# A third of layer 1's modulation vector computed by TensorE matmuls in place of VectorE dot products

## The diff under test

Group 2 of layer 1 (parts 4 and 5: the FFN's scale and gate) is taken from the dots and computed in eight `modk` pieces on TensorE. Pieces 0 and 1 stand just before layer 1's `wout`, pieces 2 to 7 between the sums of squares of the tail behind it, and `mturn` stands in that tail behind `late(6)`, ahead of the FFN's normalisation. Group 1 (parts 2 and 3) stays as 16 dots, all in the mixer, spread over the projections 4 to 15; the eight dots in the FFN are gone. Pieces 2 to 5 land in memory that holds the FFN's hidden values later on, and the loads of pieces 2 to 7 are issued together on the queue, right before the first weight chunk of layer 1's FFN. The bytes read stay the same.

```diff
--- before.py
+++ after.py
@@ -43,9 +43,9 @@
 
 GROUPS, MW = 3, 2048
 DOTS = {0: dict([(x, 3) for x in range(4, 6)] + [(x, 2) for x in range(6, 19)]),
-        1: dict([(x, 2) for x in range(4, 13)] + [(x, 1) for x in range(13, 19)])}
-FFN_DOTS = {("ffn_in", 0): 3, ("ffn_out", 0): 3, ("ffn_in", 1): 2}
+        1: dict([(x, 2) for x in range(4, 8)] + [(x, 1) for x in range(8, 16)])}
 SLOTS = 3
+DOT_GROUPS = {0: (1, 2), 1: (1,)}
 X_PIECES = 2
 
 PB, PG, PCW, PCB, PGN, PCOLS = 0, 48, 80, 86, 88, 92
@@ -196,6 +196,7 @@
                 late(2 + i)
                 steps("sq", 0, ((0,), (1, 2), (3, 4), (5, 6, 7))[i])
                 if more:
+                    modk(1, 2, ((2, 3), (4, 5), (6,), (7,))[i])
                     if i < 3:
                         ahead(1 + i)
                 if i < 3:
@@ -204,6 +205,7 @@
             if more:
                 order.append(("rstd",) + nxt + (0,))
                 late(6)
+                order.append(("mturn", 1, 2))
                 steps("nrm", 0, range(3))
                 late(7)
                 take(6)
@@ -229,7 +231,7 @@
 
     for L in range(DEPTH):
         z, t, s, d = list(range(TT_ALL)), list(range(6)), list(range(12)), list(range(12))
-        m = list(range(2 * KT, 6 * KT))
+        m = [16 * g + i for g in DOT_GROUPS[L] for i in range(16)]
         for x, (name, j, _) in enumerate(W_IN):
             order.append(("proj", L, x))
             if 1 <= x <= 3:
@@ -245,7 +247,7 @@
             for _ in range(DOTS[L].get(x, 0)):
                 order.append(("dot", L, m.pop(0)))
             if x == max(DOTS[L]):
-                order.extend(("mcoef", L, i) for i in range(2, 5 if L else 6))
+                order.extend(("mcoef", L, g) for g in DOT_GROUPS[L])
         while d:
             if s:
                 order.append(("suffix", L, s.pop(0)))
@@ -270,29 +272,16 @@
             if a == 0:
                 order.append(("fold", L))
         order.append(("msq", L, tiles[-1]))
-        if L == 0:
-            modk(1, 0, (0, 1))
+        modk(1, 2 * L, (0, 1))
         order.append(("wout", L))
         tail(L, 0)
         first = 0
-
-        def dots(kind, b):
-
-            for _ in range(FFN_DOTS.get((kind, b), 0)):
-                order.append(("dot", 1, m.pop(0)))
-                if not m:
-                    order.append(("mcoef", 1, 5))
-
         for b, nb in enumerate(BLOCKS):
             if normal_pairs(L, b):
                 order.append(("ffn_in", L, b, first))
-                if L:
-                    dots("ffn_in", b)
             if L == 0:
                 order.append(("fast", L, b))
             order.append(("ffn_out", L, b))
-            if L:
-                dots("ffn_out", b)
             first += nb
         tail(L, 1)
     return order
@@ -486,10 +475,21 @@
     return n - 2 * RING if n - RING in KEPT else n - RING
 
 
+def apart(p):
+
+    return PIECES[p][:3] == ("modk", 1, 2) and 2 <= PIECES[p][3] < 6
+
+
 def piece_before(p):
 
+    if apart(p):
+        return PLAN.n0[("wout", 1)] + KT
+    if PIECES[p][:3] == ("modk", 1, 2) and PIECES[p][3] >= 6:
+        return PLAN.n0[("wout", 1)] + KT
     if PIECES[p][1:3] == (1, 0) and PIECES[p][3] < 2:
         return PLAN.n0[("proj", 0, 19)] + RAW + RING - 1
+    if PIECES[p][1:3] == (1, 2) and PIECES[p][3] < 2:
+        return PLAN.n0[("proj", 1, 17)] + RAW + RING - 1
     if PIECES[p][1:] == (1, 0, 7):
         return PLAN.n0[("late", 0, 0, 0)] + 11
     return PLAN.n0[PIECES[p - 2]] + RAW + RING - 1
@@ -570,6 +570,12 @@
             with hidden:
                 g_hi = sb("g_hi", [P, 8, TOK], F32R, stack=hidden)
                 g_lo = sb("g_lo", [P, 8, TOK], F32R, stack=hidden)
+            piece_place = ExitStack()
+            with piece_place:
+                two_low = sb("two_low", [P, 2, MW], stack=piece_place)
+                sb("before_two_high", [P, 8 * TOK - 2 * MW], stack=piece_place)
+                two_high = sb("two_high", [P, 2, MW], stack=piece_place)
+            piece_apart = [t[:, j, :] for t in (two_low, two_high) for j in range(2)]
             with norm:
                 sb("before_rstd", [P, 7, TOK], stack=norm)
                 rstd = sb("rstd", [P, TOK], stack=norm)
@@ -621,6 +627,7 @@
 
 
         first_in = [sem(f"first_in{j}") for j in range(KT - 2)]
+        apart_in = [sem(f"apart_in{j}") for j in range(4)]
         mod_in, mod_used = [sem(f"mod_in{j}") for j in range(2)], sem("mod_used")
         vec_in, vec_silu = sem("vec_in"), sem("vec_silu")
         tile_in, tile_used = [sem(f"tile_in{j}") for j in range(SLOTS)], sem("tile_used")
@@ -757,13 +764,17 @@
 
         def piece_at(p):
 
+            if apart(p):
+                return piece_apart[PIECES[p][3] - 2]
             return raw0[:, p - 2, :] if 2 <= p < KT else mraw[:, p % 2, :]
 
         def piece_in(p):
 
+            if apart(p):
+                return apart_in[PIECES[p][3] - 2], 16
             if 2 <= p < KT:
                 return first_in[p - 2], 16
-            return mod_in[p % 2], 16 * (1 + sum(1 for q in range(p % 2, p, 2) if not 2 <= q < KT))
+            return mod_in[p % 2], 16 * (1 + sum(1 for q in range(p % 2, p, 2) if not apart(q) and not 2 <= q < KT))
 
         def o_at(b, h):
             pr, hp = divmod(h, 2)
@@ -870,9 +881,11 @@
             sp.dma_start(one_d[:, :], wide[:, 256:384]).then_inc(one_in, 16)
 
             def piece(p):
-                if p >= KT:
-                    sp.wait_ge(tile_used, L0_TILES)
-                    sp.wait_ge(mod_used, max(q for q in range(p) if q % 2 == p % 2 and not 2 <= q < KT) + 1)
+                if apart(p):
+                    sp.wait_ge(ylo_ready, 6 + len(tiles_of(1)))
+                elif p >= KT:
+                    sp.wait_ge(tile_used, L0_TILES if PIECES[p][2] == 0 else len(TILES))
+                    sp.wait_ge(mod_used, max(q for q in range(p) if q % 2 == p % 2 and not apart(q) and not 2 <= q < KT) + 1)
                 sp.dma_start(piece_at(p), modw[p]).then_inc(piece_in(p)[0], 16)
 
             sp.dma_start(posr[:, :, :], pos_row).then_inc(x_in, 16)
@@ -1880,7 +1893,7 @@
                     dve.scalar_tensor_tensor(tile_at(t), tile_at(t), 1.0, vec_at(1 - L), ALU.mult, ALU.mult,
                                              accum_out=modT[:, m, 1 - L:2 - L]).then_inc(tile_used, 1)
                 elif kind == "mcoef":
-                    a, b = KT * e[2], KT * e[2] + KT
+                    a, b = 16 * e[2], 16 * e[2] + 16
                     dve.wait_ge(tile_used, TILE[("dot", L, b - 1)] + 1)
                     for v in range(2 - L):
                         bias = dve.tensor_tensor(modT[:, a:b, v], modT[:, a:b, v], col(L, PB + a, b - a), ALU.add)
```

## The program it belongs to

```python
def rmsnorm(x, g):
    xf = x.astype(jnp.float32)
    y = xf * lax.rsqrt(jnp.mean(xf * xf, axis=-1, keepdims=True) + RMS_EPS)
    return (y * g.astype(jnp.float32)).astype(x.dtype)

def modulate(h, shift, scale):
    return h * (1 + scale) + shift

def token_mixer(h, w_in, w_dec_f, b_dec_f, w_dec_b, b_dec_b, gla_norm_w, conv_w, conv_b, w_out, s_f0, s_b0):
    p = h @ w_in
    ...
    y = jnp.concatenate([y_gla, y_four, y_conv], axis=-1) @ w_out
    return y, s_f, s_b

def ffn_sublayer(x, shift, scale, gate, g_pre, g_post, w_ffn_in, w_ffn_out):
    h = modulate(rmsnorm(x, g_pre), shift, scale)
    a, u = jnp.split(h @ w_ffn_in, 2, axis=-1)
    y = (jax.nn.silu(a) * u) @ w_ffn_out
    return x + gate * rmsnorm(y, g_post)

    # reference(), for each of the two layers
        mod_lat = jnp.split((jax.nn.silu(c) @ w_mod[i] + b_mod[i])[:, None, :], N_MOD, axis=-1)
        mod_ctx = jnp.split((jax.nn.silu(c_ctx) @ w_mod[i] + b_mod[i])[None, None, :], N_MOD, axis=-1)
        ...
        y_lat, _, _ = token_mixer(h_lat, *mix_w, s_f, s_b)
        x = x + mod_lat[2] * rmsnorm(y_lat, g_mix_post[i])
        x = ffn_sublayer(x, mod_lat[3], mod_lat[4], mod_lat[5], g_ffn_pre[i], g_ffn_post[i], w_ffn_in[i], w_ffn_out[i])
```

## Where the time went without the edit

| | |
|---|---|
| time, median of 3 (us) | 1608.1 (1608.07 to 1609.34) |
| the profiled execution: time, span (us) | 1608.07, 1606.3 |
| TensorE busy, whole span (us) | 1542.8 (96%) |
| VectorE busy | 861.7 (54%) |
| ScalarE, GpSimd busy | 568.2 (35%), 592.9 (37%) |
| 1300 to 1460 us (layer 1's FFN): TensorE busy, VectorE busy | 160.00, 51.05 |
| 1050 to 1145 us (layer 1's mixer): TensorE busy, VectorE busy | 94.45, 69.67 |
| one dot in layer 1, VectorE (ns) | 1224, 32 of them from 999.6 to 1453.8 us |
| TensorE's waits from 999 to 1146 us | 1.1 for ScalarE's `vtok`, 0.6 for VectorE's `h_lo` |
| load of one 512 KB chunk or tile, issue to landing (us) | 3.7, 4.3 |

### Profiler output for the unedited kernel

The page is one execution under the profiler, slowest core; times in us unless marked ns, Lnnn a source line. Parts: engine busy times, 40 slices in busy tenths (PEclk is TensorE's granted clock), DMA queues, the critical chain, the costliest instruction groups (busy, mean ns, idle before and its releaser), DMA issues.

```text
span 1606.3 us, 22916 instructions
## 1 busy us (share of the span) xinstructions
PE 1542.8 (96%) x9056; PEld 1388.5 (86%) x9056; DVE 861.7 (54%) x1316; ACT 568.2 (35%) x916; POOL 592.9 (37%) x309
## 2 busy tenths in 40 slices
PE   5999999999999999999999989999999999999997
PEld 2899999886899999999998769888898888888887
DVE  1576888536756326661465675477656332322237
ACT  4644214425444214441243255432525321231221
POOL 0532211245325524653255223332152544444441
PEclk9999999999999999999999999999999999999999
DMA  9544431355322212222122341653040333322321
GB/s 370 199 166 153 160 123 62 113 172 206 118 63 70 79 37 95 74 72 66 53 80 91 119 158 53 209 198 105 28 158 27 107 106 128 128 94 92 104 82 63
DMA packets 54062, 183.93 MB, mean 115 GB/s; under 512 B 5650, under 2 KB 10642, under 8 KB 51028
## 3 DMA queue, kind: packets, MB, share of 16 engines
q1 hardware_dynamic: 47826, 168.85, 30.9%
q10 hardware_dynamic: 6146, 13.83, 2.5%
HBM read 171.13 MB, written 11.53 MB: 114 GB/s over the span
## 4 chain that ended last, share of the span: by engine, by line
PE 89%; DVE 3%; ACT 3%; DMA 2%; POOL 1%; issue 1%; SPq 1%; DVEq 0%; ACTq 0%; POOLq 0%
PE A L1022 61%; PE A L1274 8%; PE N L1274 4%; PE G L1274 4%; PE G L1329 1%; PE A L1208 1%; PE A L1202 1%; PE G L1177 1%; DMA raw<-modw 1%; PE G L1136 1%; DMA raw<-stream 1%; PE A L1170 1%; PE N L1190 1%; PE A L1216 1%; PE N L1120 1%
## 5 line engine op out<-in xcount | busy, mean ns | idle before, releaser
L960 POOL TENSOR_TENSOR w_lo<-raw,w_hi 128x1024 fp32r<-128x1024 f32 (+2 forms) x163 | 385.7, 2368 | 659.7 <-ACT w_hi L1356 622.5
L1022 PE MATMUL A<-h_hi,w_hi 128*128 128x512 f32 (+2 forms) x1264 | 416.3, 360 | 22.5 <-POOL h_lo L1005 10.4
L1022 PE MATMUL A<-h_hi,w_lo 128*128 128x512 f32 (+2 forms) x1264 | 406.2, 352 | 0.0
L1022 PE MATMUL A<-h_lo,w_hi 128*128 128x512 f32 (+2 forms) x1264 | 406.0, 352 | 0.0
L1356 ACT ACTIVATE w_hi<-raw 128x1024 fp32r<-128x1024 f32 (+2 forms) x163 | 167.3, 1028 | 379.2 <-PE A L1022 336.0
L1022 PEld LDWEIGHTS A<-h_hi,w_hi 128*128 128x128 f32 x1264 | 237.1, 192 | 66.1 <-POOL h_lo L1005 16.2
L1022 PEld LDWEIGHTS A<-h_hi,w_lo 128*128 128x128 f32 x1264 | 239.0, 192 | 22.0
L1022 PEld LDWEIGHTS A<-h_lo,w_hi 128*128 128x128 f32 x1264 | 239.4, 192 | 21.1 <-issue 0.5
L1022 PE MATMUL A<-g_hi,w_hi 128*128 128x384 f32 (+2 forms) x480 | 146.2, 347 | 3.8 <-DVE g_lo L1847 2.0
L1022 PE MATMUL A<-g_lo,w_hi 128*128 128x384 f32 (+2 forms) x480 | 145.2, 345 | 0.0
L1022 PE MATMUL A<-g_hi,w_lo 128*128 128x384 f32 (+2 forms) x480 | 145.0, 345 | 0.0
(11 more groups left out here) (313 smaller groups left out, 2648.2 us busy)
## 6 DMA issues: line engine op xcount, KB each, us to landing
raw<-stream SPq DMA_DIRECT2D x150, 512.0 KB, 3.7
mraw<-modv SPq DMA_DIRECT2D x54, 512.0 KB, 4.3
mraw<-modw SPq DMA_DIRECT2D x10, 1024.0 KB, 6.4
raw<-pairs SPq DMA_DIRECT2D x18, 512.0 KB, 4.8
raw<-modw SPq DMA_DIRECT2D x6, 1024.0 KB, 14.7
x<-x_keep ACTq DMA_DIRECT2D x4, 1536.0 KB, 13.5
raw<-stream SPq DMA_DIRECT2D x16, 384.0 KB, 3.1
bg<-modv SPq DMA_DIRECT2D x10, 512.0 KB, 4.1
```

What stands on the lines that cost most here:

```text
L960: pool.tensor_tensor(lo, like_chunk(n, raw[:, n % RAW, 0:WIDTH[n]]), hi.bitcast(F32), ALU.subtract).then_inc(lo_done, 1)
L1022: m = pe.matmul(dst[:, at:at + t1 - t0], a, b[:, k, t0:t1], start=(first and p == 0), stop=(last and p == 2))
```

## Expected

TensorE was taken to bound nearly every stretch the change touches. 7.7 + 0.6 - 1.9 - 3.0 + 3.0 = +6.4 us gave 1614.5 us, range 1609.5 to 1620; faster 0.06, same 0.10, slower 0.84.

## Measured

The edit cost 0.75% of the run time.

The kernel after takes 1620.3 us (1617.9 to 1621.9, four runs) beside 1608.1 us before: a ratio of 1.0075, 95% interval 1.0062 to 1.0087, so 12.3 us slower. The forecast was slower by 6.4 us.

The account below looks back on a forecast made before the run.

Parts of the forecast that it names:

- Dot products off VectorE gain nothing: Layer 1's sixteen dot products run on VectorE while TensorE is kept busy, so taking them away gives about nothing.
- Eight pieces of TensorE work, 7.7 us, less 1.9 us in a gap: Eight pieces add 7.7 us, serial with the projections; two fill 1.9 us of TensorE's 2.86 us idle before layer 1's output projection.
- Transposes and a later normalisation 3.6 us: Tail and FFN head: four transposes add 0.6 us; normalisation behind the new coefficients starts some 3 us later, TensorE standing still.
- Three microseconds of clock back in the projection: Layer 1's output projection: some 3 us lost to lower clock behind the 2.86 us gap expected back once pieces fill it.
- The six megabytes of loads queued ahead of the next weights, a microsecond or two and outside of the sum: Pieces' loads queued ahead of the next weights may add a microsecond or two, not counted in the +6.4 us.

## Review

### Why the prediction was wrong: direction right, size half

The forecast was 1614.5 us, slower by 6.4; the kernel took 1620.3 us, slower by 12.3 (ratio 1.0075, interval 1.0062 to 1.0087). It added four terms and left the loads of the pieces outside of the sum. Two of these five steps failed: the clock's 3 us did not come back, and the loads, put at a microsecond or two, cost 4.8.

**The main cause of the loss is TensorE's own added work and what stands around it in one tail.** Between the last mean-square matmuls of layer 1's mixer and the sum of squares of the second half, the kernel after takes 76.17 us, the kernel before 62.41. Three parts make these 13.8 us: six pieces on TensorE 6.6 us, the loads of these pieces standing in the queue ahead of the FFN's weights 4.8 us, and the coefficients standing ahead of the normalisation 2.7 us; the projection ahead of them gave 0.4 us back. These are lengths in one profiled execution of each kernel, which lie 14.2 us apart where the medians lie 12.3 us apart. With these sizes in place of its own, the forecast's sum would have been 13.7 us and not 6.4.

**Dot products off VectorE gain nothing: right.** From 1300 to 1560 us TensorE has no wait in either kernel. In the mixer, from which eight of the sixteen dots went, the 82 us up to 1121.27 before and 1122.74 after are the same to 0.1 us. VectorE has 24.5 us less to do in all, and no one had waited for it.

**Eight pieces of TensorE work, 7.7 us, less 1.9 us in a gap: right, 0.8 us too low.** The two pieces ahead of the projection cost nothing: the wait there fell from 2.86 to 0.80 us. With the loads of the other six left out, and their matmuls kept, their stretch of the tail was 6.6 us longer than before, 1.1 us a piece, where the sum had 5.8.

**Transposes and a later normalisation 3.6 us: right, a little less.** With both moved behind the normalisation, the stretch at the head of the FFN went back from 12.21 to 9.55 us (9.49 before): 2.7 us.

**Three microseconds of clock back in the projection: wrong.** This step failed. The prediction let the pieces fill the gap ahead of the projection, so that the clock stays up behind it, and took the time at low clock as gained. The granted clock did what was expected: 0.50 from 1165 to 1170 us before, 1.00 after. But TensorE only came sooner to weights that weren't there, with a new wait of 2.72 us, and the stretch shrank by 0.36 us. Two rows of the trace of before pointed to it: ScalarE's conversion of the fifth chunk waited 8.06 us for its load, and TensorE already waited 1.38 us for another chunk later in the projection.

```profile
1173.83 2.23 ACT L1351 ACTIVATE h_hi<-raw 128x1024 fp32r<-128x1024 f32 x2 [8.06 <-DMA raw<-stream]
...
1184.83 0.39 PE L1022 MATMUL A<-h_hi,y_ctx 128*128 128x256 f32 x1 [1.38 <-POOL x_ctx L960]
```

Running at half clock had hidden most of this. With filler matmuls put into the kernel before, the clock held as well, and 0.6 us came back. With the reload of `x`, two megabytes read at the same time, moved behind the weight chunks, the stretch was 3.2 us shorter than before, 2.7 us of it from matmuls that no longer ran at low clock. So the three microseconds were there, behind a second limit. The Trainium skill, page "TensorE: Matmul & The Clock Gate", section "What's actually happening", says that TensorE's clock is set to half or full by how busy the engine has lately been. The trace agrees here: the clock is 0.50 behind the gap of 2.86 us and 1.00 where the pieces leave 0.80 us of it.

**The six megabytes of loads queued ahead of the next weights, a microsecond or two and outside of the sum: wrong in size.** This is the larger miss, 4.8 us. TensorE uses the FFN's first weight chunk only at the head of the FFN, 23 us behind its conversion in the kernel before (1218.10 and 1195.12). But ScalarE converts it ahead of the first square of the tail, and takes its instructions in order. The chunk landed 16.5 us after its issue and not 3.7; ScalarE stood 6.3 us at its conversion; the square came late, and TensorE waited 2.96 us. Behind that wait it ran at half clock (PEclk 0.66 from 1205 to 1210 us), so two pieces took 3.3 in place of 1.9 us. With the loads left out the loss was gone, and the whole kernel took 1.0048 of the time before in place of 1.0075. With all of them kept, but queued behind the FFN's first two and three chunks, it was gone from that stretch as well, 18.67 beside 18.68 us. So in that stretch it is the order in the queue and not the bytes. The Trainium skill, page "DMA: Bandwidth & Descriptors", section "Queues, rings and completion order", says that each DMA engine takes the descriptors of a ring in order. The trace agrees as far as landings show it: the pieces' three pairs, issued from 1181.79, 1182.74 and 1183.85 us on, landed after 6.6, 11.3 and 15.8 us (medians), and the chunk, issued at 1185.99, behind them at 1202.5.

**Where luck comes in, and what stays open.** Up to the output projection the profiled executions lie as much as 4 us apart without a known cause: the mixer's last mean-square matmuls stand at 1159.24 us before, 1160.63 after and 1163.48 with the filler and the reload moved. Behind it one part is plain in the trace: a dip to half clock at the head of layer 1's FFN, worth 2.1 to 2.2 us, which the kernel before has and the kernel after has not. So the difference of these two executions is smaller by it than what the change adds in the tail, and nothing in the forecast stood for that. Of the six other versions profiled, two have it. Whether a kernel has it each time can't be said from one profile of each. The version with the loads queued later gained 4.8 us in its stretch, but in the whole came to 1.0062 beside the 1.0075 of the kernel after, with overlapping intervals. It has the dip, which would account for 2.1 us of the rest; that it does is not shown.

### What to carry to other kernels

That its own data are needed late does not make a prefetch free: look at what is queued behind it, which engine converts or consumes that, and what that in-order engine does next. Here a chunk that TensorE needed some 20 us later held up a square needed at once, and moving the burst behind two to three chunks of half a megabyte took the 4.8 us of its stretch away. And before counting a higher clock or a filled gap as gain, look for the next wait of the same stretch: a load that the slow engine only just did not wait for takes the gain back.

### What the runs showed of the hardware that was not expected

- The loss at low clock is not tied to an instruction. With the pieces' matmuls cut away and a wait of 2.30 us ahead of them kept, the next product took 4.5 us in place of 3.1.
- The length of a wait alone did not tell whether the clock fell. At one place in the output projection TensorE waited 2.72 us in the kernel after and 3.11 us with the loads queued later, and the granted clock stayed at 1.00; with the loads left out it waited 2.85 us there, and the clock from 1179 to 1181 us was 0.50. So the part of the loss that is low clock need not be the same in every execution.
- In both kernels in which a widened tile had moved the tiles behind it by four bytes a partition, the 384 matmuls of 512 columns that read `g_hi` and `g_lo` in layer 1's FFN followed each other in 0.233 us in place of 0.227, some 2.5 of the 3.2 us by which this FFN was longer; those on `h_hi` and `h_lo` stayed at 0.227. It was seen beside another edit and not tried alone.
